# A hybrid decoder block on eight cores: one stream of 1 MB weight blocks, modulation vectors split between TensorE and VectorE, own-token products in raw float32, stages interleaved

**Profiler page.** The page is one execution under the profiler, slowest core; times in us unless marked ns, Lnnn a source line. Parts: engine busy times, 40 slices in busy tenths (PEclk is TensorE's granted clock), DMA queues, the critical chain, the costliest instruction groups (busy, mean ns, idle before and its releaser), DMA issues.

```text
span 1070.5 us, 8227 instructions; the slowest of 8 cores (1051.7 to 1070.5 us)
## 1 busy us (share of the span) xinstructions
PE 767.4 (72%) x2962; PEld 417.5 (39%) x2962; DVE 532.8 (50%) x848; ACT 225.4 (21%) x327; POOL 218.2 (20%) x89
## 2 busy tenths in 40 slices
PE   3265759968999666475699948866777667676666
PEld 1154546757888535463366635211111111111111
DVE  3899989797889578968785584000000000000001
ACT  5111113330223222353553331000000000000000
POOL 0011115340345006744642260000000000000000
PEclk9578788996999968785685578999999999999999
DMA  9999989969996998678765269999999999999997
GB/s 270 315 296 301 299 258 286 318 212 278 287 309 203 307 310 291 221 238 278 236 243 175 75 240 279 339 328 329 333 323 338 326 331 332 321 341 321 338 325 276
DMA packets 83018, 305.74 MB, mean 286 GB/s; under 512 B 9233, under 2 KB 9377, under 8 KB 81953
## 3 DMA queue, kind: packets, MB, share of 16 engines
q1 hardware_dynamic: 82978, 305.22, 88.1%
HBM read 304.66 MB, written 0.52 MB: 285 GB/s over the span
## 4 chain that ended last, share of the span: by engine, by line
DMA 54%; DVE 25%; PE 17%; issue 1%; SPq 1%; ACT 1%; POOL 0%; DVEq 0%; ACTq 0%
DMA raw<-in_wstream 35%; DMA modw<-in_mstream 18%; DVE modw L1196 12%; PE ps L424 4%; PE ps L869 2%; PE ps L621 2%; PE ps L429 2%; DVE gt L1317 2%; DVE hmL L1526 1%; DVE kn L1352 1%; PE ps L430 1%; DVE wlo L1180 1%; PE ps L646 1%; PE ps L480 1%; PE ps L631 1%
## 5 line engine op out<-in xcount | busy, mean ns | idle before, releaser
L1196 DVE CUSTOM_DVE_ANT_0 modw<-modw,silu_c 128x1024 f32<-128x1024 f32 x192 | 287.6, 1519 | 67.7 <-DMA modw<-in_mstream 66.1
L394 POOL TENSOR_TENSOR wlo<-raw,whi 128x1024 fp32r<-128x1024 f32 x81 | 214.9, 2666 | 423.1 <-ACT whi L904 423.0
L869 PE MATMUL ps<-raw,u_own 128*64 128x512 f32 x704 | 190.1, 632 | 78.6 <-DMA raw<-in_wstream 75.7
L1484 DVE TENSOR_TENSOR hT<-gs,ps 128x256 f32<-128x256 f32 x11 | 4.6, 422 | 382.6 <-ACT gs L990 382.6
L904 ACT ACTIVATE whi<-raw 128x1024 fp32r<-128x1024 f32 x105 | 109.5, 1052 | 157.3 <-PE ps L424 102.7
L869 PEld LDWEIGHTS ps<-raw,u_own 128*64 128x64 f32 x704 | 39.3, 138 | 228.5 <-DMA raw<-in_wstream 213.7
L869 PE MATMUL ps<-raw,hT 128*64 128x512 f32 x352 | 95.6, 623 | 38.1 <-DMA raw<-in_wstream 38.0
L424 PE MATMUL ps<-whi,hmH 128*128 128x512 f32 x208 | 91.7, 441 | 23.9 <-DVE wlo L1180 23.3
L424 PE MATMUL ps<-hmH,whi 128*128 128x512 f32 (+1 forms) x112 | 49.5, 442 | 62.1 <-DVE hmL L1526 44.3
L424 PE MATMUL ps<-whi,hmL 128*128 128x512 f32 x208 | 89.9, 432 | 0.0
L424 PE MATMUL ps<-wlo,hmH 128*128 128x512 f32 x208 | 88.6, 426 | 0.0
(11 more groups left out here) (240 smaller groups left out, 791.4 us busy)
## 6 DMA issues: line engine op xcount, KB each, us to landing
raw<-in_wstream SPq DMA_DIRECT2D x369, 512.0 KB, 18.7
modw<-in_mstream SPq DMA_DIRECT2D x192, 512.0 KB, 6.9
xT<-in_xt SPq DMA_DIRECT2D x4, 1024.0 KB, 14.4
w1s<-in_w SPq DMA_DIRECT2D x4, 1024.0 KB, 11.1
tab<-in_tabs SPq DMA_DIRECT2D x1, 900.0 KB, 6.9
x1T<-in_x_own SPq DMA_DIRECT2D x1, 512.0 KB, 4.7
out_y<-x1T SPq DMA_DIRECT2D x2, 256.0 KB, 2.1
vec<-in_vecs SPq DMA_DIRECT2D x1, 279.0 KB, 18.8
```

Source lines behind the costliest of these rows:

```text
L394: TT(wlo[n][:, :], raw[RAW_RING[s][0]][:, :], whi[n][:, :].bitcast(F32), ALU.subtract).then_inc(low_pool, 1)
L869: ins = mm(ps[a * OWN:(a + 1) * OWN, bank, :], x, w[:, a * U:(a + 1) * U], start=first, stop=last)
L1196: V.tensor_tensor_reduce(out=w, in0=w, in1=silu_c[:, half * W:(half + 1) * W], scale=1.0, scalar=0.0, op0=ALU.mult, op1=ALU.add, accum_out ...
```

**Starting point.**

| what | value |
|---|---|
| time, median of 3 runs | 1071.26 us (1071.03 to 1071.57) |
| the profiled execution, span of its slowest core | 1070.5 us |
| spans of the eight cores | 1051.7 to 1070.5 us |
| moved by one core | 305.74 MB, mean 286 GB/s |
| busy: TensorE / VectorE / ScalarE / GpSimd | 767.4 / 532.8 / 225.4 / 218.2 us |
| chain that ended last | DMA 54%, VectorE 25%, TensorE 17% |

**Computes.**

```python
mod = silu(c) @ w_mod + b_mod                      # (2048) x (2048, 12288)
sh_a, sc_a, g_a, sh_f, sc_f, g_f = split(mod, 6)
hmix = rms_norm(x, gain) * (1 + sc_a) + sh_a
proj = hmix @ w_in                                 # 2048 x 4672, cut into:
# u 512 (pooling); gla q 256, k 256, v 512, gate 512, low 16;
# nsa q 1024, kc vc 512, ksl vsl 512, kwn vwn 512, gates 48
pool_out = pool_mixer(u)                           # trailing windows 2/4/8/16
gla_out = rms_norm(gated_linear_attention(q, k, v, decay)) * silu(g)
nsa_out = compressed + selected + sliding attention, 16 heads of 64
x = x + g_a * (concat(pool_out, gla_out, nsa_out) @ w_out)
hf = rms_norm(x, gain2) * (1 + sc_f) + sh_f
gate, up = split(hf @ w_ffn_in, 2)                 # 2048 x 11264
return x + g_f * ((silu(gate) * up) @ w_ffn_out)   # 5632 x 2048
```

**Patch.**

- Every weight block is 1 MB, 128 x 2048, in one stream (`LOADS`) over 17 named slots, each filled again when its last reader is done.
- The modulation matrix: the two vectors that the first norm needs (32 blocks, "front") go through TensorE as rows, in four column groups of 32 with silu(c) as stationary, and are turned back to columns. The four others (64 blocks, "back") are accumulated on VectorE by one instruction for each block into a 128 x 2048 tile, and summed over partitions on TensorE.
- Of the 64 back blocks 37 stand beside `narrow`, `K0`, `CB` and `K1`, 11 beside the own-token blocks and 16 inside the FFN (`BACK_FFN`); before, none was in the FFN.
- The products of own tokens (u, q, g, out) take raw float32 blocks with no split; low parts of the others are all on VectorE, none on GpSimd.
- Key norms, compression, the own-token blocks and the attention steps are interleaved one by one.

```diff
+SLOTS = ["s0", "s1", "s2", "s3", "s4", "s5", "s6", "s7", "s8", "h0", "h1", "h2", "ow", "kt", "x1", "x2", "x3"]
+PAIR_LOADS = ([("kqv", n) for n in range(8)] + [("narrow", 0)] + [("k0", n) for n in range(4)]
+              + [("c", n) for n in range(4)] + [("k1", 0), ("k1", 1), ("w1", 0), ("k1", 2), ("w1", 1), ("k1", 3),
+                                                ("w1", 2), ("w1", 3)])
+EARLY = ["s5", "s4", "s8", "s6", "s7", "h0", "h1", "h2"]
+LATE = ["ow"] + EARLY[:4] + ["kt", "x1", "x2", "x3"] + EARLY[4:]
...
+def load_order():
+    order = []
+    for j in range(KD // 2):
+        order += [("front", 4 * j + q) for q in range(4)] + [("kqv", j)]
+    back = iter([("back", n) for n in range(NBACK)])
+    def some(n):
+        return [next(back) for _ in range(n)]
+    rest = [u for u in PAIR_LOADS if u[0] != "kqv"]
+    for n, unit in enumerate(rest):
+        order.append(unit)
+        if unit[0] != "w1":
+            order += some(3 if n else 1)
+    own = OWN_ORDER[:FFN_AT]
+    for n, unit in enumerate(own):
+        order.append(unit)
+        if n in BACK_BESIDE:
...
+    for n in range(len(FFN_UNITS)):
+        order.append(("ffn", n))
+        if n in BACK_FFN:
+            order += some(1)
+    assert not list(back) and len(set(order)) == len(order)
+    return order
+BACK_BESIDE = (2, 5, 8, 11, 13, 15, 17, 19, 21, 23, 25)
+BACK_FFN = tuple(GU_END[g] - 1 - n for g in range(1, 9) for n in (6, 2))
...
+        def arrived(unit):
+            name, _, fill = SLOT_ROWS[unit]
+            return landed[name], 16 * fill
+        def consumed(unit):
+            kind, n = unit
+            if kind == "front":
+                return [(front_used, n + 1)]
+            if kind == "back":
+                return [(back_steps, n + 1)]
+            if kind == "kqv":
+                return [(slab_used, 2 * n + 1), (slab_low, 2 * n + 2)]
+            if kind == "narrow":
+                return [(slab_low, NARROW + 1)]
+            if kind == "w1":
+                return [(c_block, 2 * n + 2)]
+            if kind in ("k0", "c", "k1"):
+                return [(slab_low, {"k0": K0, "c": CB, "k1": K1}[kind] + 2 * n + 2)]
+            return [(unit_used, OWN_AT[unit] + 1)]
...
-                sp.dma_start(modw[m % MOD_SLOTS][:, :], mstream[m * P:(m + 1) * P, :]).then_inc(
-                    mod_landed[m % MOD_SLOTS], 16)
-            sp.dma_start(silu_c[0:1, :], c_row).then_inc(c_landed, 16)
-            sp.dma_start(tab[:, :], tabs).then_inc(tab_landed, 16)
+            def load(unit):
+                name, before, _ = SLOT_ROWS[unit]
+                for of, count in consumed(before) if before is not None else cleared(name):
...
 
             def slab_ready(s):
-                pe.wait_ge(*low_done(s))
-                return whi[SPLIT_RING[s][0]], wlo[SPLIT_RING[s][0]]
+                pe.wait_ge(slab_low, s + 1)
...
+                for n, (x_, w_) in enumerate(((xa, wa), (xb_, wa), (xa, wb))):
                     lhs, rhs = (x_, w_) if x_stationary else (w_, x_)
-                    ins = mm(acc, lhs, rhs, start=first and n == 0, stop=last and n == 2)
+                    ins = mm(acc_, lhs, rhs, start=first and n == 0, stop=last and n == 2)
                 return ins
 
-            def both(acc, x2, wa, wb, first, last):
-                mm(acc, x2, wa, start=first, stop=False)
...
+            def halves(bank, x, w, first, last):
+                for a in range(2):
+                    ins = mm(ps[a * OWN:(a + 1) * OWN, bank, :], x, w[:, a * U:(a + 1) * U], start=first, stop=last)
+                return ins
+            def front(j):
+                if j:
+                    pe.wait_ge(front_added, j)
+                else:
+                    pe.wait_ge(*after("c_ready", 1))
+                for q in range(4):
+                    w = block_ready(("front", 4 * j + q))
+                    for i in range(4):
+                        ins = mm(ps[32 * i:32 * i + 32, 3, :], cst[:, 4 * q + i, :], w[:, i * U:(i + 1) * U],
+                                 start=q == 0, stop=q == 3)
+                    ins.then_inc(front_used, 1)
+            def turn_front(j):
+                pe.wait_ge(mrow_saved, j + 1)
+                for c in range(4):
+                    ins = mm(ps[:, 3, c:c + 1], mrow[:, c * P:(c + 1) * P], pick, start=True, stop=True)
+                ins.then_inc(front_turned, 1)
+            def turn_back(v, bank, col):
+                pe.wait_ge(back_steps, KD * (v + 1))
+                for c in range(KD):
+                    ins = mm(ps[:, bank, col + c:col + c + 1], acc[:, c * P:(c + 1) * P], ones[:, 0:1], start=True, stop=True)
+                ins.then_inc(back_turned, 1)
+            def kq_slab(j):
+                hi, lo = slab_ready(2 * j)
+                raw = block_ready(("kqv", j))
+                for kk in range(2):
+                    k = 2 * j + kk
+                    pe.wait_ge(hm_lo, k + 1)
+                    for c in range(2):
+                        col = slice(kk * 256 + c * P, kk * 256 + (c + 1) * P)
+                        three(ps[:, c, :], hmH[:, k, :], hmL[:, k, :], hi[:, col], lo[:, col], False, k == 0, k == KD - 1)
+                pe.wait_ge(own_ready, 2 * j + 2)
+                for kk in range(2):
+                    ins = mm(ps[kk * OWN:(kk + 1) * OWN, 2, 0:256], own[:, 2 * j + kk, OWN:P],
+                             raw[:, kk * U + 256:(kk + 1) * U], start=j == 0, stop=j == KD // 2 - 1)
+                ins.then_inc(slab_used, 1)
+            def v_rows(j, kk):
+                hi, lo = slab_ready(2 * j + 1)
+                k, col = 2 * j + kk, slice(kk * U, (kk + 1) * U)
+                for t in range(T):
+                    tok = slice(t * P, (t + 1) * P)
+                    ins = three(ps[:, 4 + t, :], hmH[:, k, tok], hmL[:, k, tok], hi[:, col], lo[:, col], True,
+                                k == 0, k == KD - 1)
+                    if k == KD - 1 and t < T - 1:
+                        ins.then_inc(blocks["v"][0], 1)
+                if kk == 1:
+                    ins.then_inc(slab_used, 1)
 
...
+            def u_block(n):
+                w = block_ready(("u", n))
+                for i in range(4):
+                    k = 4 * n + i
+                    ins = mm(ps[:, 2, :], own[:, k, :], w[:, i * U:(i + 1) * U], start=k == 0, stop=k == KD - 1)
+                ins.then_inc(unit_used, 1)
+            def q_block(n):
+                w = block_ready(("q", n))
+                if n == 0:
+                    tile_free("kv1", 1)
+                for i in range(2):
+                    k = 2 * n + i
+                    ins = halves(5, own[:, k, OWN:P], w[:, i * W:(i + 1) * W], k == 0, k == KD - 1)
+                ins.then_inc(unit_used, 1)
+            def g_block(n):
+                w = block_ready(("g", n))
+                if n == 0:
+                    pe.wait_ge(*after("kcT_saved", 1))
+                    pe.wait_ge(*after("bd_saved", 2))
+                    pe.wait_ge(back_added, 2)
+                for i in range(2):
+                    for a in range(2):
+                        k = 4 * n + 2 * i + a
+                        ins = mm(ps[a * OWN:(a + 1) * OWN, 3, :], own[:, k, OWN:P],
+                                 w[:, (2 * i + a) * U:(2 * i + a + 1) * U], start=k < 2, stop=k >= KD - 2)
+                ins.then_inc(unit_used, 1)
+            def out_block(k):
+                w = block_ready(("out", k))
+                if k == 0:
+                    pe.wait_ge(*after("pool_hi", 1))
+                elif k == 4:
+                    pe.wait_ge(*after("gla_hi", 1))
+                elif k >= 8:
+                    pe.wait_ge(nsa_saved, k // 4 - 1)
+                for half in range(2):
+                    ins = halves(half, mixT[:, k, :], w[:, half * W:(half + 1) * W], k == 0, k == KD - 1)
+                ins.then_inc(unit_used, 1)
 
             def turn_group(g):
                 pe.wait_ge(gu_saved, g + 1)
...
+            u_block(0)
+            compress(1, 8)
+            compress(1, 12)
+            q_block(0)
+            q_block(1)
+            turn_compressed_keys()
+            u_block(1)
+            compressed_values()
+            q_block(2)
+            q_block(3)
+            u_block(2)
+            turn_keys(0)
+            turn_keys(1)
+            q_block(4)
+            q_block(5)
+            u_block(3)
...
+            g_block(2)
+            pool_mix()
+            cmp_scores()
+            g_block(3)
+            attention_step(0)
+            turn_cmp()
+            out_block(0)
+            attention_step(1)
+            cmp_values()
+            fold_gate()
+            out_block(1)
+            for i in range(2, 2 * PAIRS + 3):
+                attention_step(i)
+                if i == 4:
+                    turn_gla()
+                elif i == 5:
+                    out_block(2)
+                elif 6 <= i < 10:
+                    out_block(i - 3)
+                elif i == 10:
```

(256 more changed lines are left out.)

1057 lines of the change are left out of this document (427 added, 630 removed).

**Estimate beforehand.** The prediction took DMA to bound the FFN at 332 GB/s and no single engine to bind ahead of it. Its sum was 1071 + 51 - 18 - 59 = 1045 us, range 1000 to 1090.

**Effect.** New time over old: 1.0383, so slower.

The changed kernel took 1112.33 us (median, 1108.91 to 1115.97) against 1071.14 us of the kernel before: a ratio of 1.0383, 95% interval 1.0343 to 1.0423. It is slower by 3.8%, outside the predicted 1000 to 1090 us. The spans of the two profiled executions are 1107.1 and 1070.5 us, 36.6 us apart.

A forecast was written before the change was run, and what follows sets the result against it.

The forecast's parts named there:

- standing still ahead of it: Ahead of the FFN, before 659 us: time in which the load stream stands still, forecast to shrink by 59 us.
- The step that failed: All-token projections, from 190 to 400 us: forecast 10 us less, with no working given.
- The 16 blocks moved into the FFN: FFN: 16 modulation blocks, 16.8 MB, move into the already full stage and cost 51 us at 332 GB/s.
- Loading ahead of the FFN: Before the FFN: 13 slots of 1 MB opened earlier should hold 11 against about 5 MB before, giving 18 us back.
- The own-token blocks and the attention: From 400 us to the FFN: 30 us less up to 528 us, then 14 less around the attention steps.
- The first stage: Before 190 us: fewer VectorE modulation instructions, but front blocks cost TensorE up to 70 us; 5 us less forecast.
- The case for slower: Ahead of the FFN: front chain delays eight rounds by 3 to 5 us, VectorE fills the middle; 1084 us; slower 0.29.

**Why the prediction was wrong.**

The prediction was 1045 us: 51 us more for 16 modulation blocks moved into the FFN, 18 less for blocks loaded ahead of the FFN, and 59 less for standing still ahead of it. The changed kernel took 1112.33 us. The main cause is the order of the loads in the one queue, ahead of the FFN: with each projection block one round earlier in it, and one wait added, the same kernel took 1033.31 us.

**The step that failed: 10 us less in the stretch of the all-token projections.** It took 82 us more: 300 us against 218, at 168 GB/s against 275. The prediction gave no working for these 10 us; it went by which engine would be full, and its case for a slower kernel had VectorE fill this part. No engine was full; VectorE was busy 141 of 300 us. What the prediction left out is that the change sets 37 modulation blocks of 1 MB beside 12 projection blocks in one queue. The cause is the order in the single load queue against the order in VectorE's program. Each projection block stood behind three modulation blocks whose slots came free only by the accumulations that VectorE does just before it wants the projection block. The chain of waits shows ten transfers of 8.5 to 11.8 us there, one every 25 to 34 us but for one gap of 48, in which VectorE and ScalarE did nothing, and TensorE little in seven of the ten. They make 98.7 of the 300 us; VectorE's waits for the high parts of projection blocks came to 124.6 us. With the projection blocks one round earlier in the queue and the same bytes, slots and blocks (and one more wait of TensorE, for a modulation vector that was to be added anyway), the stretch took 216 us and the kernel 1033.31 us, a ratio to before of 0.9588 (0.9528 to 0.9649). So the queue's order is the main cause of the outcome: without it the rebuilt kernel is 4% faster than the kernel before, with it 3.8% slower.

TensorE's granted clock in the stretch also fell, from 0.87 to 0.75, and was 0.83 with the other order. That is no rival of size: TensorE's busy time there went from 182 to 198 us and back to 179, with 19 us of compression products in the 198 and 14 in the 179, while the stretch went from 218 to 300 and back to 216.

The kernel before did not have this loop, though it had no more room for blocks in flight (nine slots of 0.5 MB against five of 1 MB): its queue asked for the projection block five blocks ahead, and set the modulation blocks of a step behind it. VectorE's waits in its stretch were 35, 42.2 us in all and none above 2.7 us. The size of the blocks is not the cause: with halves of 0.5 MB in the same order the stretch took 299 us.

**The 16 blocks moved into the FFN: right.** Predicted 51 us more; with them neither loaded nor accumulated the last stage was 48 us shorter, 385 us against 433.

**Loading ahead of the FFN: right in its bytes.** Predicted 11 MB ahead of the FFN. The FFN's 138.4 MB and the 16.8 MB beside it are 155.2; the window of 426 us at 338 GB/s moved 144, so 11 had come before. With the moved blocks the stage grew by 22 us where 51 - 18 = 33 was forecast. Of the 11 us between the two, 8 are the rate, 338 GB/s where the forecast had kept 332; no step of the prediction has that. In the kernel with the other queue order the last stage ran at 334 GB/s and grew by 29 us.

**The own-token blocks and the attention: right in kind, too small.** Predicted 44 us less for the raw products, the missing waits for GpSimd and the end of the attention; measured 67 less (250 to 183 us, at 305 GB/s against 225). Some of it is work that changed places, as three quarters of the compression's products went out of this stretch and the pooling columns came in; no run separates that. Had the failed step come as forecast, the sum with these sizes would be 1071 - 10 - 67 + 22 = 1016 us; the kernel with the other queue order took 17 us more than that, 8 in the stretch of the projections and 8 in the last stage.

**The first stage: 5 us less forecast, none measured.** It ends at about 191 us in both. The price of the front rows (the modulation blocks that go through TensorE) was put at up to 70 us, from the rate of two column groups; it was half: TensorE was busy 34.1 us with the 32 blocks of 1 MB.

**The case for slower** that the prediction gave, 1084 us, had the front's chain and a full VectorE as its reasons. Neither held: the first stage was no longer than before, and VectorE was busy less than half of the middle. It had the right sign for other reasons, and its FFN that starts 20 us earlier was 35 us too good: the FFN began 15 us later.

On the bound that stayed: the FFN moved 338 GB/s with the DMA engines 0.99 busy. The Trainium skill (HBM Reference, Specifications) gives about 358 GB/s as a core's share when both cores of a pair read; the trace lies 6% under it and so is near it. The transfers that closed the loop here took 8.5 to 11.8 us, with other blocks ahead of them in the queue, while 1 MB costs 3.1 us in the full stream; so a transfer waited for costs more than its own bytes. The Trainium skill (DMA: Bandwidth & Descriptors, Measured) has 6.15 us for a transfer of 1 MB, issued from GpSimd and with the pair's other core idle; the transfers here are longer than that.

**What to carry to other kernels.**

When several kinds of blocks share one queue that goes in order, write down for each block what its consumer has done when it asks for it, and what must have been released for the queue to reach it; if both are the same instruction, every round can hold a whole transfer, and neither free slots nor idle engines show it beforehand. Put the block that many engines wait for one round ahead of the blocks that only fill. The sign in a profile is a DMA share near one half, no engine full, and a chain that goes from the accumulation to the queue to a transfer and back.

**What the runs showed of the hardware.**

Four column groups of 32 on TensorE, each with its own 512 columns of float32, took 3.57 to 4.39 us for 32 records, 4 MB of weights (3.57 and 3.62 at a granted clock of 1.00, 4.34 and 4.39 at 0.81). Two groups of 64 took 1.87 us for 8 records, 1 MB, at 1.00. So with four groups side by side a MB of weights took 0.9 to 1.1 us, with two 1.9 us: in these two cases twice the groups halved the time for the same bytes.

Splitting one 128 x 2048 accumulation on VectorE, 2.35 us, in two of 128 x 1024 cost next to nothing: four halves in a row, each waiting for the earlier step of its own half, took 4.87 us, two whole ones 4.81 us. The chain of waits lists 1.05 us of "issue" between such halves, but VectorE is busy throughout in that time; those are not pauses.
